# A bias added in PSUM by VectorE, and attention masks read straight from PSUM, in a decoder layer on eight cores

### What does this kernel compute?

```python
proj = h @ w_in[l] + b_in[l]
q, k, v, zg = jnp.split(proj, [...], axis=-1)
...
# attention: blocks of 128 queries, keys of this block and the one before, window 128
scores = jnp.where(mask, scores, -jnp.inf)
p = jnp.exp(scores - m)
p = p / (jnp.sum(p, axis=-1, keepdims=True) + jnp.exp(sink - m))
out = jnp.einsum('bngrqk,bnkgd->bnqgrd', p.astype(v.dtype), vw)
...
# gated block
z = jax.nn.gelu(zg)
u, vv = jnp.split(z, 2, axis=-1)
vv = layernorm(vv, ln_g, ln_b)
```

### Which lines change?

z's bias: before, a ninth matmul with ones and a row of biases ended each of the 16 z sums. Now the biases are repeated on all 128 partitions by the load, and VectorE adds them to the sum in its PSUM bank; ScalarE's Gelu waits for that.

Masks: before, ScalarE copied the turned weights from PSUM to `pc_sb`, and VectorE made both masked parts from the copy. Now VectorE reads the turned weights in PSUM for both masks; the copy is gone, and the bank is given back after the second mask.

```diff
-    brow_d = dram("brow", [1, 512])
+    brow_d = dram("brow", [128, 512])
...
-                pool.h.dma_start(out=brow_sb[0:1, :], in_=brow_d).then_inc(c_brow, 16)
+                pool.h.dma_start(out=brow_sb[:, :], in_=brow_d).then_inc(c_brow, 16)
...
         def z(step):                                     # TensorE
-            pe.wait_ge(c_brow, 16)
...
                 for d in range(8):
-                    pe.h.matmul(pz[:, 0:512].rearrange("p (s w) -> p s w", s=2), hm_sb[:, d, j * 128:(j + 1) * 128],
-                                wm2[:, :, d, :], start=d == 0, stop=False)
-                pe.h.matmul(pz[:, 0:512], ones_sb[:, :], brow_sb[:, :], start=False, stop=True).then_inc(p_z, 1)
+                    m = pe.h.matmul(pz[:, 0:512].rearrange("p (s w) -> p s w", s=2), hm_sb[:, d, j * 128:(j + 1) * 128],
+                                    wm2[:, :, d, :], start=d == 0, stop=d == 7)
+                m.then_inc(p_z, 1)
...
         def turned(step):                                # TensorE
-            free[b] = (a_pt, n + 1)
+            free[b] = (d_mk, 2 * n + 2)
...
         def z(step):                                     # ScalarE
-                act.wait_ge(p_z, 4 * t + j + 1)
+                act.wait_ge(d_zb, 4 * t + j + 1)
...
-        def turned(step):                                # ScalarE
-            n = step[1]
-            act.wait_ge(p_t, n + 1)
-            if n:
-                act.wait_ge(p_pv, n)
-            act.h.activation(pc_sb[:, 1, :, :].rearrange("p h q -> p (h q)"), BANK["t", n].bitcast(BF16),
-                             AF.Copy).then_inc(a_pt, 1)
...
         def z(step):                                     # VectorE
             _, t, pair = step
+            dve.wait_ge(c_brow, 16)
+            for i in range(2):
+                n = 4 * t + 2 * pair + i
+                dve.wait_ge(p_z, n + 1)
+                pz = BANK["z", t, 2 * pair + i]
+                dve.h.tensor_tensor(pz, pz, brow_sb[:, :], ALU.add).then_inc(d_zb, 1)
...
         def masked(step):                                # VectorE
             n = step[1]
-            dve.wait_ge(a_pt, n + 1)
+            dve.wait_ge(p_t, n + 1)
+            if n:
+                dve.wait_ge(p_pv, n)
+            pt = BANK["t", n].bitcast(BF16).rearrange("p (h q) -> p h q", h=8)
             for kb in range(2):
-                dve.h.tensor_tensor(pc_sb[:, kb, :, :], pc_sb[:, 1, :, :],
-                                    tri_sb[:, 1 - kb, :].unsqueeze(1).to_broadcast([128, 8, 128]),
+                dve.h.tensor_tensor(pc_sb[:, kb, :, :], pt, tri_sb[:, 1 - kb, :].unsqueeze(1).to_broadcast([128, 8, 128]),
                                     ALU.mult).then_inc(d_mk, 1)
```

More of the change, by code:

```diff
@@ L294, in build_program @@
     a_q, a_z, a_u, a_lv = [semaphore(n) for n in ("a_q", "a_z", "a_u", "a_lv")]
-    a_lrs, a_ex, a_pt, a_y = [semaphore(n) for n in ("a_lrs", "a_ex", "a_pt", "a_y")]
+    a_lrs, a_ex, a_y = [semaphore(n) for n in ("a_lrs", "a_ex", "a_y")]
     d_con, d_bp, d_ap, d_a, d_dn = [semaphore(n) for n in ("d_con", "d_bp", "d_ap", "d_a", "d_dn")]
@@ L301, in build_program @@
     d_yg, d_wo, d_far, d_sq, d_sk = [semaphore(n) for n in ("d_yg", "d_wo", "d_far", "d_sq", "d_sk")]
+    d_zb = semaphore("d_zb")
     g_pn, g_yg, g_ap = [semaphore(n) for n in ("g_pn", "g_yg", "g_ap")]
@@ L950, in weighted @@
                              AF.Copy).then_inc(a_y, 1)
-        do = {"sq": sq, "rs": rs, "up": up, "k": k, "q": q, "z": z, "u": u, "ln": ln, "X": exps, "T": turned,
-              "PV": weighted}
+        do = {"sq": sq, "rs": rs, "up": up, "k": k, "q": q, "z": z, "u": u, "ln": ln, "X": exps, "PV": weighted}
         act.h.dma_start(out=cvec_sb[:, :], in_=cvec_d).then_inc(c_cvec, 16)
@@ L1207, in make_in_maps @@
         "wup2": up_units(f("ffn2_w_gate")[0], f("ffn2_w_up")[0]), "wdn2": down_units(f("ffn2_w_down")[0]),
-        "win": win, "wout": wout, "cvec": cvec, "brow": b_in[1280:1792][None, :],
+        "win": win, "wout": wout, "cvec": cvec, "brow": np.repeat(b_in[1280:1792][None, :], 128, axis=0),
         "bvrep": np.repeat(b_in[640:768][None, :], 128, axis=0),
```

### Where does the old version spend its time?

One profiled execution on the slowest core, in us unless ns is written; L12 is line 12 of the kernel. 1 busy time (PEld: TensorE's weight loads), 2 busy tenths in 40 slices (PEclk: granted clock), 3 DMA queues, 4 the chain that ended last, 5 costly groups with the idle time before them and its releaser, 6 DMA issues.

```text
span 1206.8 us, 17812 instructions; the slowest of 8 cores (1205.2 to 1206.8 us)
## 1 busy us (share of the span) xinstructions
PE 1184.2 (98%) x6457; PEld 588.4 (49%) x6457; DVE 533.2 (44%) x911; ACT 427.6 (35%) x569; POOL 189.2 (16%) x216
## 2 busy tenths in 40 slices
PE   6999999999999999999999999999999999999997
PEld 4566666655444444444444444444444444444444
DVE  3422332244447753365643377632757412332235
ACT  3311011224365432557233655324573222103114
POOL 0010000000102421034300014311143000000000
PEclk8999999999999999999999999999999999999999
DMA  8599333432543439544445443376334244744643
GB/s 177 104 174 193 71 55 69 84 66 53 93 76 67 73 53 142 102 71 79 77 82 87 73 84 64 70 119 110 69 68 81 46 84 86 125 78 89 115 78 140
DMA packets 36644, 109.46 MB, mean 91 GB/s; under 512 B 4048, under 2 KB 10704, under 8 KB 36560
## 3 DMA queue, kind: packets, MB, share of 16 engines
q0 software_dynamic: 23504, 90.55, 44.7%
q1 hardware_dynamic: 12912, 17.74, 5.0%
q10 hardware_dynamic: 144, 0.03, 0.0%
HBM read 190.45 MB, written 8.39 MB: 165 GB/s over the span
## 4 chain that ended last, share of the span: by engine, by line
PE 91%; DVE 3%; DMA 2%; ACT 2%; issue 1%; POOL 0%; SPq 0%; DVEq 0%; ACTq 0%; POOLq 0%
PE psf L610 25%; PE psf L614 25%; PE psf L634 23%; PE psm L817 4%; PE psm L728 2%; PE psm L751 2%; PE psm L662 2%; PE psm L740 2%; DVE pc_sb L1089 1%; DMA x_sb<-xT 1%; DMA wf_sb<-wdn 1%; PE ps_s L765 1%; PE psm L780 1%; PE psm L792 1%; PE psm L713 1%
## 5 line engine op out<-in xcount | busy, mean ns | idle before, releaser
L610 PE MATMUL psf<-h_sb,wf_sb 128*128 128x512 bf16 (+1 forms) x1464 | 324.3, 364 | 0.0
L614 PE MATMUL psf<-h_sb,wf_sb 128*128 128x512 bf16 (+1 forms) x1464 | 324.1, 364 | 0.0
L634 PE MATMUL psf<-a_sb,wf_sb 128*128 128x512 bf16 (+2 forms) x1606 | 313.5, 353 | 0.4 <-DMA wf_sb<-wdn 0.4
L1003 DVE TENSOR_TENSOR a_sb<-silu_sb,psf 128x512 bf16<-128x512 bf16 (+1 forms) x198 | 127.2, 642 | 411.4 <-PE psf L614 314.3
L886 ACT ACTIVATE silu_sb<-psf 128x512 bf16<-128x512 f32 (+1 forms) x198 | 111.0, 561 | 339.5 <-PE psf L610 332.1
L634 PEld LDWEIGHTS psf<-a_sb,wf_sb 128*128 128x128 bf16 x1606 | 153.5, 98 | 148.3 <-issue 1.7
L614 PEld LDWEIGHTS psf<-h_sb,wf_sb 128*128 128x128 bf16 x1464 | 143.3, 98 | 150.9
L610 PEld LDWEIGHTS psf<-h_sb,wf_sb 128*128 128x128 bf16 x1464 | 140.3, 98 | 143.7 <-issue 3.0
L1012 DVE SCALAR_TENSOR_TENSOR x_sb<-psf,x_sb 128x512 f32<-128x512 f32 (+2 forms) x152 | 91.1, 604 | 157.5 <-PE psf L634 157.1
L505 POOL DMA_DIRECT2D wf_sb<-wup x84 | 45.2, 539 | 513.5 <-PE psf L614 315.6
L861 ACT ACTIVATE sq_sb<-x_sb 128x2048 bf16<-128x2048 f32 x26 | 49.5, 1905 | 143.4 <-PE psm L662 104.3
(11 more groups left out here) (100 smaller groups left out, 816.4 us busy)
## 6 DMA issues: line engine op xcount, KB each, us to landing
wf_sb<-wup POOLq DMA_DIRECT2D x84, 512.0 KB, 6.3
wf_sb<-wdn POOLq DMA_DIRECT2D x31, 704.0 KB, 7.6
wm_sb<-win POOLq DMA_DIRECT2D x24, 512.0 KB, 7.7
wm_sb<-wout POOLq DMA_DIRECT2D x16, 512.0 KB, 6.3
outT<-x_sb SPq DMA_DIRECT2D x24, 256.0 KB, 3.3
x_sb<-xT SPq DMA_DIRECT2D x2, 2048.0 KB, 23.2
x_sb<-xT SPq DMA_DIRECT2D x8, 384.0 KB, 12.2
wm_sb<-wup POOLq DMA_DIRECT2D x4, 512.0 KB, 7.8
```

The source lines that it names most:

```text
L610: m = pe.h.matmul(pg[:, 0:n], w[:, 0, d, :], h_sb[:, d, c0:c0 + n], start=d == 0, stop=d == 7)
L614: m = pe.h.matmul(pu[:, 0:n], w[:, 1, d, :], h_sb[:, d, c0:c0 + n], start=d == 0, stop=d == 7)
L634: m = pe.h.matmul(po[:, 0:n], w[:, l, k * 128:(k + 1) * 128], a_sb[:, l, c0:c0 + n], start=l == 0, stop=l == 10)
L1003: dve.h.tensor_tensor(a_sb[:, lf % 11, c0:c0 + n], silu_sb[:, g % 2, 0:n], BANK["up", g][:, 0:n], ALU.mult).then_inc(d_a, 1)
```

### How long did it take before?

| what | before |
|---|---|
| median of 3 runs | 1208.75 us |
| the profiled execution's own time | 1208.38 us |
| its span on the slowest core | 1206.8 us |
| TensorE (PE) busy | 1184.2 us (98%), 6457 matmuls |
| VectorE (DVE) busy | 533.2 us (44%) |
| ScalarE (ACT) busy | 427.6 us (35%) |
| GpSimd (POOL) busy | 189.2 us (16%) |
| granted TensorE clock, mean of each core | 0.995 |
| chain that ended last, on PE | 91% |
| matmuls of the bias row (L730) | 16 |
| masks (L1089) | 32, 42.3 us |
| copies of turned weights (L942) | 16, of 1024 to 1025 ns |

### What was predicted before the run?

The prediction took TensorE, busy for 98% of the span, to bound the kernel. From 1208.8 us it summed -3.5 (bias matmuls) - 1.9 (mask waits) + 4.2 (bank) = -1.2 us and forecast 1207.5 us, range 1202.9 to 1209.8 us.

### What happened to the run time?

Change in run time: -0.2%.

| what | before | after |
|---|---|---|
| median, 13 runs each | 1208.65 us | 1206.44 us |
| ratio, 95% interval | | 0.998 (0.9972 to 0.9988) |
| the profiled execution's own time | 1208.38 us | 1206.95 us |
| its span on the slowest core | 1206.8 us | 1205.3 us |
| its span, median of the eight cores | 1205.9 us | 1202.4 us |

The kernel is faster by 0.2%, about 2.2 us. What is called the stretch here is the time from the start of the first z matmul (L728) to the start of the last gate matmul of the feed-forward groups (L610 before, L611 after, half of each `up` group; not the mixer's gates `gm`). The change acts inside it (in core 0, 333.8 to 1151.6 us before and 333.6 to 1147.0 us after). It is nearly free of chance: 817.7 or 817.8 us on all eight cores before, 813.5 us on all eight after. So each core gained 4.3 us there, and the slowest core of the chip kept about half of it.

The account below looks back on a forecast made before the run.

Parts of the forecast that it names:

- the two outcomes that it held for likeliest: For the whole kernel's time: within 0.2%, chance 0.47, and faster by over 0.2%, chance 0.42.
- Sixteen bias matmuls of 0.22 us: In the z sums: 16 matmuls with the bias row go, each holding TensorE for 0.22 us; 3.5 us gained.
- The masks' waits on TensorE: At the masks: reading one operand from PSUM ends the sharing with GpSimd, so TensorE's four waits go; 1.9 us gained.
- The additions would cost nothing: After z sums: 16 VectorE additions of about 0.7 us, hidden by a feed-forward group between z steps; nothing counted.
- The bank of the turned weights, held through both masks: At a norm's first row-sum: TensorE waits 1 us for the bank, once for each of four tiles; 4 us given back.
- the other case: At the masks from PSUM: they keep 0.68 us, end at 422.4, nothing is given back; 1203.4 us, held somewhat less likely.
- The forecast way to a slower kernel: GpSimd still stretches masks to 5.63 us; row-sums wait 4.2 us in four tiles; 1222 us; slower by over 0.2%: 0.11.

### Why was the prediction right, and where its steps were wrong?

The prediction was 1207.5 us, a small gain, in a range of 1202.9 to 1209.8 us; 1206.4 us was measured, 0.2% faster, at the border of the two outcomes that it held for likeliest (faster by more than 0.2%, and within 0.2%). The main cause of the outcome: on each core the stretch in which the change acts, from the first z matmul to the last gate matmul of the feed-forward groups, fell from 817.8 to 813.5 us, by two gains of like size. With the mask part alone it was 2.9 us shorter, with the z part alone 2.0 us. The slowest core kept about 2.2 us of the 4.3.

Sixteen bias matmuls of 0.22 us, 3.5 us: right. After the change 16 z matmuls follow each other in 3.46 us, 0.216 us each, with none for the bias between them.

The masks' waits on TensorE, 1.9 us, would end: right in mechanism, small in size. Masks with both inputs in SBUF had been stretched from 0.68 to as much as 2.86 us beside GpSimd; with one input in PSUM none of a core's 32 took over 0.687 us, beside the same GpSimd operations. The Trainium skill's page "SBUF — State Buffer", section "Who interferes with whom", says that VectorE contends with a GpSimd instruction that reads SBUF when it has two SBUF inputs, and not with at most one; the trace agrees, 2.86 against 0.68 us. The gain was 2.9 us with the masks alone. The view of waits counts only the idle time of 0.40 to 0.54 us; a wait also splits a run of four products, which then took 1.05 to 1.29 us and not 0.46 to 0.56, and that makes 2.7 us at four places. One wait for GpSimd that became 0.35 us shorter, less small losses at the row-sums, makes the rest.

The additions would cost nothing, as TensorE has a feed-forward group between two z steps: this step failed. The banks did come free in time, but the argument stopped at the bank. VectorE and ScalarE handed the delay on, through Gelu, the layer norm's statistics and its root, to the norm that VectorE applies ahead of draining the output products. TensorE's waits there rose from 0.7 to 2.3 us, which cost 1.6 us. With the layer norm set behind those products they were gone, and the stretch fell from 813.5 to 810.9 us; 1.0 us of that the kernel before had already lost at this place.

The bank of the turned weights, held through both masks, would stop TensorE for 1 us in each of four tiles, because a mask from PSUM "at full width" takes 1.21 us: the mechanism held, the rate was wrong. That rate was taken from a reduction, another operation. The masks kept 0.681 us from PSUM, and one wait was left, marked 0.2 us, which delayed its row-sum by 0.4 us. With masks made by a slower operation of 1.21 us, four waits summing to 4.1 us appeared, and the stretch was 817.7 us, that of the kernel before. The prediction had named the fast rate as the other case, with 1203.4 us; it held the slow one for somewhat likelier.

So that the time came near was luck: errors met in the sum. The bank was put at 4.2 us (its working gives 4) where about 0.5 was lost, and the masks' gain was 1 us too small; on the other side 1.6 us for the additions were left out, and about 2 of the 4.3 us that each core gained in the stretch were lost outside it.

That loss outside the stretch is in part the lateness of single cores. In the first profile the slowest core reached its first z matmul at 335.6 us and waited 1.5 us for down weights near the end; core 7 reached it at 334.4 us and did not wait for down weights, and its span was 1202.1 against 1205.3 us. In repeated runs on four cores the median core gained 3.05 us and the latest 2.75 us, but in twelve runs of the first measurement the latest of these cores stood 1.9 us above the median, against 0.4 us in the ten of the kernel before. The time from the end of the stretch to the last down matmul was 0.6 and 0.75 us longer than before in two profiles of the change. That any of this follows from the change is not shown; the widened load of the bias alone is not what spreads the cores, since with it the z part alone had the smaller spread.

The forecast way to a slower kernel, masks from PSUM still stretched by GpSimd, did not come: 0.687 us at most.

### What carries over to other kernels?

When an engine off the critical path is given a new operation, follow its result through every later step of that engine's order until something the busy engine waits for; looking at the one bank that it touches is not enough, and moving one step in the order can be worth more than the operation (2.6 us here, against the 1.6 us that the additions cost). Before trusting a longer hold of a bank, take the rate of that very operation from a row, or run it, since 0.68 or 1.21 us decided here between all of the gain and none. Count a wait that splits a run of matmuls by the run's whole length, not by the idle time alone: 2.7 us against 1.9 here. And two gains measured one by one need not add up: one wait can be shortened only once, and one appeared only with both.

### What did the runs show of the hardware that was not expected?

A product of two 2-byte tensors on VectorE, 128x1024, took 0.681 us with one of them in PSUM and 0.684 us with both in SBUF, so PSUM cost it nothing. The Trainium skill's page "VectorE: DVE Perf Modes", section "The perf-mode tier table", gives such a product its slowest rate with any operand in PSUM; the trace differs, and the measurement decides. The operation of two steps with the same tensors took 1.214 us.
